# Loading a row block of h into turned form: four transfers by row group instead of four by column quarter

### What does this kernel compute?

```python
def reference(x, meta, ...):
    h = concatenate([meta, x], axis=1)
    m = pool_mixer(h, a_w_in, a_w_group, a_scale, a_w_out)
    h = layer_norm(ALPHA * h + m, ln_mix_g, ln_mix_b)
    h = layer_norm(ALPHA * h + swiglu_ffn(h, ffn_w_gu, ffn_w_down), ln_ffn_g, ln_ffn_b)
    return h[:, N_META:]

def swiglu_ffn(x, w_gu, w_down):
    gate, up = split(x @ w_gu, 2, axis=-1)
    return (silu(gate) * up) @ w_down
```

### What does the change do?

Before, transfer n moved column quarter n of all 128 rows into 32 partitions, four pieces of 1 KB on each (32 partitions x 4 row groups x 256 columns). After it, transfer n moves all columns of row group n (32 rows) into all 128 partitions, one piece of 1 KB on each (4 column quarters x 32 rows x 256 columns). Number of transfers, their bytes and the size of a piece, the place of each number in SBUF, the semaphores and the order of issue stay as they were. `pair_place(pi, a)` is a [128, 4, 256] view.

```diff
-                src = h_dram.rearrange("(h a j g t) (q c) -> h j a q t g c", h=2, a=2, j=TT, g=QT, q=QT)[half, j, a]
+                src = h_dram.rearrange("(h a j g t) (q c) -> h j a g q t c", h=2, a=2, j=TT, g=QT, q=QT)[half, j, a]
                 for n in range(QT):
-                    sp.dma_start(pair_place(pi, a)[n * Q:(n + 1) * Q], src[n]
+                    sp.dma_start(pair_place(pi, a)[:, n], src[n]
                                  ).then_inc(z_landed[a][pi] if pi < TT else pair_landed[a], 16)
```

### What did one profiled run look like?

One profiled execution on the slowest core, in us unless ns is written; L12 is line 12 of the kernel. 1 busy time (PEld: TensorE's weight loads), 2 busy tenths in 40 slices (PEclk: granted clock), 3 DMA queues, 4 the chain that ended last, 5 costly groups with the idle time before them and its releaser, 6 DMA issues.

```text
span 1631.1 us, 18826 instructions
## 1 busy us (share of the span) xinstructions
PE 1620.8 (99%) x7169; PEld 1340.4 (82%) x7169; DVE 1052.5 (65%) x1111; ACT 608.1 (37%) x837; POOL 635.9 (39%) x440
## 2 busy tenths in 40 slices
PE   9999999999999999999999999999999999999998
PEld 7888887888888888888888888888888888888886
DVE  7758779998355556545756776676544443468866
ACT  6225454545434443434433333333333322222230
POOL 0420025025358667754456666666620000441000
PEclk9999999999999999999999999999999999999999
DMA  9563588444467666666856666665577544554542
GB/s 366 204 249 138 183 223 291 180 177 143 140 215 238 202 197 205 203 204 219 265 184 196 194 207 212 212 195 181 185 247 247 190 153 143 201 210 176 200 140 95
DMA packets 197001, 326.63 MB, mean 200 GB/s; under 512 B 8752, under 2 KB 140976, under 8 KB 188208
## 3 DMA queue, kind: packets, MB, share of 16 engines
q1 hardware_dynamic: 157216, 293.45, 53.9%
q10 hardware_dynamic: 37520, 23.60, 4.7%
q0 software_dynamic: 2176, 8.39, 1.4%
HBM read 223.16 MB, written 102.24 MB: 199 GB/s over the span
## 4 chain that ended last, share of the span: by engine, by line
PE 95%; DVE 2%; DMA 2%; issue 0%; ACT 0%; POOL 0%; SPq 0%; DVEq 0%; ACTq 0%
PE acc L1257 43%; PE acc L1287 19%; PE acc L1104 7%; PE turn L1257 7%; PE acc L1135 7%; PE turn L1287 6%; PE turn L1135 3%; PE acc L1167 1%; DVE sums L1717 1%; DMA dwr<-w_down 1%; DVE st_mix L1871 1%; DMA h_dram<-zm 1%; PE acc L1180 0%; DMA zm<-h_dram 0%; DVE split L1672 0%
## 5 line engine op out<-in xcount | busy, mean ns | idle before, releaser
L1257 PE MATMUL acc<-fa,wf 128*128 128x512 f32 x1584 | 362.8, 389 | 0.0
L1257 PE MATMUL acc<-fb,wf 128*128 128x512 f32 x1584 | 362.8, 389 | 0.0
L1257 PEld LDWEIGHTS acc<-fa,wf 128*128 128x128 f32 x1584 | 297.2, 188 | 61.8
L1257 PEld LDWEIGHTS acc<-fb,wf 128*128 128x128 f32 x1584 | 297.2, 188 | 61.8 <-issue 0.2
L1287 PE MATMUL acc<-dw,da 128*128 128x512 f32 x1386 | 315.6, 389 | 0.3 <-DVE dw L1972 0.3
L1287 PEld LDWEIGHTS acc<-dw,da 128*128 128x128 f32 x1386 | 260.1, 188 | 54.7 <-DVE dw L1972 0.7
L1857 DVE TENSOR_TENSOR wf<-wt,wf 128x512 fp32r<-128x512 f32 x132 | 130.1, 988 | 144.0 <-ACT wf L1454 144.0
L1857 DVE TENSOR_TENSOR wf<-wr,wf 128x512 fp32r<-128x512 f32 x176 | 181.8, 1039 | 38.8 <-ACT wf L1454 38.4
L936 POOL TENSOR_TENSOR wt<-wr,wt 128x512 f32<-128x512 f32 x88 | 138.7, 1577 | 154.6 <-DVE wf L1857 154.5
L1454 ACT CAST wf<-wr 128x512 fp32r<-128x512 f32 x176 | 108.7, 618 | 215.9 <-PE acc L1257 213.2
L1104 PE MATMUL acc<-mov,split 128*128 128x512 f32 x768 | 176.2, 390 | 1.8 <-DVE split L1672 1.8
(11 more groups left out here) (151 smaller groups left out, 1810.8 us busy)
## 6 DMA issues: line engine op xcount, KB each, us to landing
wr<-w_gu SPq DMA_DIRECT2D x44, 1024.0 KB, 5.2
dar<-af_dram SPq DMA_DIRECT2D x56, 704.0 KB, 4.4
af_dram<-g ACTq DMA_DIRECT2D x32, 512.0 KB, 5.5
fs<-hf_dram SPq DMA_DIRECT2D x14, 1024.0 KB, 5.6
dt_raw<-w_down SPq DMA_DIRECT2D x22, 512.0 KB, 5.5
wt_dram<-dt_t SPq DMA_DIRECT2D x22, 512.0 KB, 3.5
sa<-af_dram SPq DMA_DIRECT2D x22, 512.0 KB, 8.2
af_dram<-sx SPq DMA_DIRECT2D x22, 512.0 KB, 4.7
```

Source lines behind the costliest of these rows:

```text
L1257: mm = nc.tensor.matmul(dst, wf[:, slot, a, k, :], fa[half][i][:, v, :, k, :], start=i < 2 and k == 0 and n3 == 0, stop=k == KC - 1 and n3 ...
```

### How fast was the old version?

| | |
|---|---|
| median of 3 executions | 1632.64 us |
| profiled execution, own time | 1632.91 us |
| its span in the trace | 1631.1 us |
| TensorE (PE) busy | 1620.8 us, 99% |
| VectorE (DVE) busy | 1052.5 us, 65% |
| ScalarE (ACT) busy | 608.1 us, 37% |
| DMA, SyncE's and ScalarE's queues (q1 and q10) | 53.9% and 4.7% of 16 engines |
| the changed loads, first half (zm<-h_dram) | 32 transfers of 128 KB, median 7.1 us from issue to landing |
| the changed loads, second half (nat_gu<-h_dram) | 32 transfers of 128 KB, median 4.9 us |

### Did it help?

The kernel now needs 0.85% more time.

The changed kernel takes 1646.97 us (median) against 1632.60 us: ratio 1.0085, 95% interval 1.0065 to 1.0105. One of its four timed executions ran in a slower state, 2034.49 us at a granted clock of 0.752; it is in the median and not in the ratio, and the other three have a median of 1646.52 us. The kernel is slower, by 14.4 us between the medians (13.9 without that execution) where 5.8 us were forecast, and lies above the stated range. The profiled execution took 1646.28 us with a span of 1644.5 us, 13.4 us more than before. The instructions of TensorE, VectorE, ScalarE and GpSimd are the same in kind, number and order; only the loads differ.

The account below looks back on a forecast made before the run. The prediction took TensorE to bound the kernel, with one of its waits hanging on the changed loads. It added 5.4 us for the late landing and 0.4 us for the rest: 1632.6 + 5.8 = 1638.4 us, range 1631.5 to 1643.5.

Parts of the forecast that it names:

- the four engines: Changed loads: the source's outermost dimension of 4 puts each load on four of sixteen DMA engines, a quarter of 420 GB/s.
- no slack: Second half's mixer, VectorE from 229.9 to 258.1 us: a later landing there moves the end one for one.
- TensorE's 1.8 us: TensorE's wait for VectorE's weight split; an earlier landing could return at most these 1.8 us.
- the landing: First turned row block VectorE waits for: two row blocks at 5.0 instead of 2.3 us each, 5.4 us more.
- later blocks land ahead of VectorE's delayed arrival: Row blocks behind the first landing arrive before VectorE needs them; with the second half's loads, only 0.4 us added.
- the second half's loads: Loads issued well ahead of use; together with the later blocks, only 0.4 us added.
- The way to the other side: Sixteen engines share each load, 128 partitions lift 232 GB/s towards 420, TensorE's 1.8 us wait vanishes: 1630.8 us; no separate chance.

### Why was the prediction right about the four engines and wrong in its size?

The prediction was 1638.4 us, 5.8 us above the kernel before; measured were 1646.97 us, 14.4 us above. The direction came about for the reason it gave. The size missed in three steps.

**The main cause.** The new source pattern has an outermost dimension of 4, so each changed load is carried by four DMA engines of sixteen. A burst of them runs at 97 GB/s where the old form ran at 232. With pieces of the same size out of the same region into the same 128 partitions, and only their order changed so that the outermost dimension is another (the pieces then land permuted), it ran at 191 GB/s with 8 and the kernel was as fast as before with 16 (1631.23 against 1632.30 us, ratio 0.9993, interval 0.9984 to 1.0002). The small packets say the same: 12 fewer for each of the 64 loads with an outermost 4, 8 fewer with 8, as many with 16. The Trainium skill, page "DMA: Bandwidth & Descriptors", section "Why a DMA increments its semaphore by 16 and not by 1", states this rule, the largest number of engines up to 16 that divides the slowest dimension of both patterns. These traces agree with it, with 4, 8 and 16.

**Where it reaches TensorE.** The prediction said that VectorE has no slack between its first turned row block and the weight split that TensorE awaits. That held: the first transpose began 8.3 us later (238.2 instead of 229.9 us), and the splits behind it ended 8.2 us later. But it took TensorE's 1.8 us for one wait at the split that ended at 258.1 us. There were two, and the new wait of 8.1 us is the earlier one, of 0.2 us at the split that ended at 245.3 us (253.6 us after the change).

**First step that was mis-sized: the landing, 8.3 us and not 5.4.** The prediction took a quarter of the 420 GB/s of mixed traffic, 105 GB/s, and counted two row blocks of 512 KB. Nothing in the rows said that a burst which ran at 232 GB/s would leave each engine the share of 420; that this came out near was partly luck. The rate was 97, so that a block took 5.4 us instead of 2.26, which makes 2 x (5.4 - 2.26) = 6.3 us. The other 2.0 us came from two row blocks loaded 18 us earlier, which it left out: with these two put back in the old form, VectorE began at 236.15 us, 6.3 us late.

**Second step, missing: the clock.** The prediction charged a wait one for one. But TensorE came out of its 8.1 us wait at a granted clock of 0.50 and made 14 matmuls in 6.0 us; 29 fit into the 6.3 us behind them. After the second wait of 2.9 us the granted clock was 0.66 over 5 us. Its busy time grew by 4.7 us for the same instructions. In the kernel before, whose longest wait there was 1.6 us, the granted clock stayed at 1.00 from 230 to 300 us. Against this, the 1.6 us wait that the kernel already had at 256.6 us vanished, as TensorE itself was late by then. The Trainium skill, page "TensorE: Matmul & The Clock Gate", section "Part 1: The HAM clock gate (the "warmup" mystery)", describes the same two levels, 1.2 and 2.4 GHz; the traces show both.

**Third step that failed: "later blocks land ahead of VectorE's delayed arrival", priced with 0.4 us together with the second half's loads.** They did land ahead of their own transposes. But they kept their four engines busy, SyncE issued them slowly (the 24 loads took 41.8 us to issue instead of 13.9), and the loads behind them went out late. A store which VectorE needs before it may overwrite the tile then took 8.3 us instead of 5.3, and TensorE waited 2.9 us for accumulators. With only the first four row blocks in the new form this second wait was gone (and the kernel took 1644.34 us against 1633.24); with only those four in the old form it was there alone, 4.1 us long, and the kernel took 1638.38 us against 1633.24. So the two losses have separate causes: the first is how late the first blocks land, the second comes from the blocks behind. Whether these delay the store by the work they leave on the engines or by the late issue of what follows them, no run here separates.

**What held.** The second half's loads cost nothing: with the first half's alone changed the kernel took 1646.74 us, and 1646.97 with all. The way to the other side that the prediction named, sixteen engines and 128 partitions, is what the pattern with 16 outermost does: there TensorE's wait fell from 1.8 to 0.7 us, but the time can't be told from that before (1631.23 against 1632.30 us).

**The sum.** In the profiles: the wait for the split 8.1 us instead of 1.8, a new wait of 2.9, other small waits 0.7 us less, 4.7 us more of busy time, most of it at half clock. Together 13.2 us, of a span 13.4 us longer.

**What stays open.** With only the first four row blocks new, the first landing came 3.4 us later than with all of them new (241.67 against 238.23 us), and TensorE waited 11.8 us. That loads with 16 engines behind loads with four slow those down further was not foreseen and is not explained by a run.

### What carries over to other kernels?

Look at the outermost dimension of both patterns of a DMA, not only at its bytes and pieces: where the layout allows it, bring one that is a multiple of 16 to the front. Here that is not free: rows ahead of quarters in the source put the pieces in other partitions, as in the kernel with 16 outermost, whose h was permuted. Check the DMA share beside the rate: 0.27 at 96 GB/s was the sign that four engines worked and twelve stood idle. Count the work that a transfer leaves on each engine, as loads and stores behind it pay even when it lands in time. And price a new wait of TensorE with the half clock that follows it: here 8.5 us of waits brought 4.7 us more. It does not follow every wait: with the first two row blocks put back, a second wait of 2.7 us was followed by a granted clock of 1.00.

### What did the runs show of the hardware that was not expected?

- Loads carried by four engines were slow to issue too. In the first half, of SyncE's issue instructions for them the median took 1.28 us and the longest 5.2 us, against 0.43 and 1.2 us before; in the second half, where they are spread out, the median was 0.59 us against 0.43.
- 128 KB loads of sixteen engines, each spread over 128 partitions, moved at 301 to 307 GB/s in one part of the burst and at 193 to 219 GB/s in another, so spreading over the partitions did not bring the burst to the 410 to 430 GB/s of the mixed traffic.
- With eight engines the rate was steady at 191 GB/s, 24 GB/s for each, the same as with four (97 GB/s). In the old form, onto 32 partitions, all sixteen were busy the whole time from 230 to 237 us and moved 222 GB/s, 14 GB/s for each. So four engines instead of sixteen made the burst 2.4 times slower (97 against 232 GB/s) and not four times.
